# A decoder step on eight cores: x loaded in two halves, modulation blocks shared out 18, 28 and 18 over three rounds

### What is the reference?

```python
for l in range(DEPTH):                                     # DEPTH = 2, D = 1024, D_FF = 2816
    mods = (silu(c) @ w_ada[l] + b_ada[l]).reshape(B, 1, 9, D)
    sh, sc, g = mods[:, :, 0], mods[:, :, 1], mods[:, :, 2]
    f = swiglu(x * (1.0 + sc) + sh, w_ffn_in[l, 0], w_ffn_out[l, 0])
    x = layernorm(ALPHA * x + 0.5 * g * f, ln_g[l, 0], ln_b[l, 0])
    sh, sc, g = mods[:, :, 3], mods[:, :, 4], mods[:, :, 5]
    h = x * (1.0 + sc) + sh
    y = even_mixer(h) if l % 2 == 0 else odd_mixer(h)       # attention + retention, or short convolution
    x = layernorm(ALPHA * x + g * y, ln_g[l, 1], ln_b[l, 1])
    sh, sc, g = mods[:, :, 6], mods[:, :, 7], mods[:, :, 8]
    f = swiglu(x * (1.0 + sc) + sh, w_ffn_in[l, 1], w_ffn_out[l, 1])
    x = layernorm(ALPHA * x + 0.5 * g * f, ln_g[l, 2], ln_b[l, 2])
```

### What was edited?

x is loaded in two sets of four loads, of 512 of its 1024 columns each: the first ahead of modulation blocks 1 to 3, the second behind these and the first weight chunk. TensorE transposes the second set between the products of the first half. Of the 64 blocks behind the first eight, round 0 takes 18 (none in its first group, six in each other), round 1 28 (seven a group) and round 2 18, where it was 24, 24 and 16; quads 3 and 6 cross from one round into the next, and their two parts are joined in the fold. Weight chunks are asked for when chunk c begins, up to c + 3, where it was c + 4. The tables and small parameters are loaded and prepared behind round 0. Constants for cut modulation blocks, which no block used, are gone.

```diff
...
@@ -149,10 +149,10 @@
 
 def ada_after():
 
-    plan, i = {(0, 0, 1): (4, 5), (0, 0, 2): (6, 7)}, FIRST
-    for g in range(FG):
-        steps = {0: (4, 5, 6), 10: (0, 1, 2, 4)}.get(g, (0, 1, 2, 3, 4, 5, 6) if g < ROUNDS[0][1] else (0, 1, 2, 4, 5, 6))
-        for step in steps:
+    plan = {(0, 0, 1): (4, 5), (0, 0, 2): (6, 7)}
+    i = FIRST
+    for g in range(1, FG):
+        for step in (0, 1, 2, 3, 4, 5, 6) if ROUNDS[1][0] <= g < ROUNDS[1][1] else (0, 1, 2, 4, 5, 6):
             plan[(g, step // 4, step % 4)] = (i,)
             i += 1
     assert i == ADA_ITEMS
@@ -164,14 +164,41 @@
 
 def ada_used_after(g, step):
 
-    return max([FIRST] + [i + 1 for (h, q, k), items in ADA_AFTER.items() for i in items if (h, 4 * q + k) <= (g, step)])
-
-
-def fold_after(g, q, k):
-
-    done = ada_used_after(g, 4 * q + k - 1)
-    earlier = ada_used_after(g, 4 * q + k - 2)
-    return done // KT - 1 if done > FIRST and done % KT == 0 and earlier < done else None
+    return max([FIRST] + [i + 1 for (h, q, k), items in ADA_AFTER.items() for i in items if 0 < h and (h, 4 * q + k) <= (g, step)])
+
+
+def round_of(g):
+
+    return [r for r, (g0, g1) in enumerate(ROUNDS) if g0 <= g < g1][0]
+
+
+def sums_plan():
+
+    ends = {}
+    for (g, q, k), items in ADA_AFTER.items():
+        for i in items:
+            if i >= FIRST:
+                ends[(i // KT, round_of(g))] = (g, 4 * q + k, i)
+    return [(quad, r, g, step, i) for (quad, r), (g, step, i) in ends.items()]
+
+
+SUMS = sums_plan()
+ROUND_OF_ADA = {i: round_of(g) for (g, q, k), items in ADA_AFTER.items() for i in items}
+
+
...
 def out_tiles(n):
...
-NFIRST = CONST["sel_first"][1]
+NFIRST = CONST["fold"][1]
...
-                while next_w[0] < FREE_FROM + 6 and (WIDE_FROM if next_w[0] == NEW_SLOT else before_in_slot(next_w[0])) <= c + 1:
+                ahead = 0 if c < WIDE_FROM - 1 else 1
+                while next_w[0] < FREE_FROM + 6 and (WIDE_FROM if next_w[0] == NEW_SLOT else before_in_slot(next_w[0])) <= c + ahead:
...
             sp.dma_start(first_columns[:, :, :, :].rearrange("p t v c -> p (t v c)"), a["b_first"]).then_inc(ev("const_in"), 16)
-            for j in range(TT):
-                sp.dma_start(x[:, j, :], a["x_in"][j * 128:(j + 1) * 128, :]).then_inc(ev(f"x_in{j}"), 16)
+            def load_x(half):
+
+                w = slice(512 * half, 512 * half + 512)
+                for j in range(TT):
+                    sp.dma_start(x[:, j, w], a["x_in"][j * 128:(j + 1) * 128, w]).then_inc(ev("x_rest" if half else f"x_in{j}"), 16)
+
+            load_x(0)
+            for i in range(1, 4):
+                ada_load()
             load_chunk()
-            for i in range(1, FIRST):
+            load_x(1)
+            for i in range(4, FIRST):
                 ada_load()
             load_chunk()
             for i in range(ADA_RING):
                 ada_load()
+            load_chunk()
             ada_bias_load(1)
-            load_chunk()
-            sp.dma_start(const[:, NFIRST:], a["t_const"][:, NFIRST:]).then_inc(ev("tables_in"), 16)
-            for tile, name in ((fg_raw[:, :, :].rearrange("p t h -> p (t h)"), "w_fg"), (b_fg[:, :], "b_fg"),
-                               (conv_w[:, :, :].rearrange("p j t -> p (j t)"), "conv_w"),
-                               (conv_old[:, :, :, :].rearrange("p t s j -> p (t s j)"), "conv_in")):
-                sp.dma_start(tile, a[name]).then_inc(ev("params_in"), 16)
-            sp.dma_start(page_ids[:, :], a["pages_in"][0].partition_broadcast(128)).then_inc(ev("ids_in"), 16)
-
             for r, (g0, g1) in enumerate(ROUNDS):
                 for g in range(g0, g1):
                     for q in range(2):
                         w_refill(AT["in", 0, g, q])
                         for k in range(4):
-                            if fold_after(g, q, k) is not None:
-                                store_quad(fold_after(g, q, k))
+                            for n in sums_after(g, 4 * q + k - 1):
+                                if closes(n):
+                                    store_quad(SUMS[n][0])
                             for i in ADA_AFTER.get((g, q, k), ()):
                                 if i >= FIRST:
                                     ada_load()
-                    if g == 1:
+                    if g == ROUNDS[0][1] - 1:
...
             def ada(i):
 
                 into = ps[:, ada_bank(i), :]
-                first, last = (i % 4 == 0, i % 4 == 3) if i < FIRST else (i % KT == 0, i % KT == KT - 1)
...
+                if i < FIRST:
+                    first, last = i % 4 == 0, i % 4 == 3
                 else:
-                    pe.wait_ge(*ada_landed(i))
-                    for u in range(4):
-                        mm = pe.matmul(into[32 * u:32 * u + 32, :], columns(u), (first_ada[i] if i < FIRST else ada_w[i % ADA_RING])[:, u, :],
-                                       start=first, stop=last)
+                    first, last = i % KT == 0 or ROUND_OF_ADA[i - 1] < ROUND_OF_ADA[i], i in [v[4] for v in SUMS]
+                    if first:
+                        pe.wait_ge(ev("sums_copied"), STAGES + parts_of(i // KT - 2)[-1] + 1 if i // KT > 2 else STAGES)
+                pe.wait_ge(*ada_landed(i))
+                for u in range(4):
+                    mm = pe.matmul(into[32 * u:32 * u + 32, :], cond_act[:, 2 * (i % 4) + u // 2 if i < FIRST else i % KT, :],
+                                   (first_ada[i] if i < FIRST else ada_w[i % ADA_RING])[:, u, :], start=first, stop=last)
                 mm.then_inc(ev("ada_used"), 1)
 
...
             def fold(quad):
 
-                pe.wait_ge(ev("sums_copied"), quad + 2)
-                pe.matmul(ps[:, fold_bank(quad), :], cst("fold"), ada_sums[:, :], start=True, stop=True).then_inc(ev("folded"), 1)
+                n = parts_of(quad)
+                pe.wait_ge(ev("sums_copied"), STAGES + n[-1] + 1)
+                mm = pe.matmul(ps[:, fold_bank(quad), :], cst("fold"), ada_sums[:, :], start=True, stop=len(n) == 1)
+                if len(n) > 1:
+                    mm = pe.matmul(ps[:, fold_bank(quad), :], cst("fold"), ada_part[:, :], start=False, stop=True)
+                mm.then_inc(ev("folded"), 1)
+
+            def turn_x(j, half, bank):
+
+                for t in range(4):
+                    mm = pe.transpose(ps[:, bank, t * 128:(t + 1) * 128], x[:, j, (4 * half + t) * 128:(4 * half + t + 1) * 128], ident)
+                mm.then_inc(ev("turned"), 1)
 
...
@@ -844,18 +876,49 @@
             pe.wait_ge(ev("const_in"), 32)
             for j in range(TT):
                 pe.wait_ge(ev(f"x_in{j}"), 16)
-                if j >= 2:
-                    pe.wait_ge(ev("x_left"), j - 1)
-                    pe.wait_ge(ev("x_right"), j - 1)
-                turn_tile(0, j, 4 + 2 * (j % 2))
+                turn_x(j, 0, 4 + j)
             for i in range(1, 4):
                 ada(i)
             first_turn(0)
 
+            def first_products(q):
+
+                w = weights(AT["in", 0, 0, q])
+                tiles = range(4 * q, 4 * q + 4)
+                for k, col in enumerate((0, 256, 128, 384)):
+                    into = ps[:, 4 + k, :]
+                    if k == 0:
+                        for t in tiles:
+                            pe.wait_ge(ev("h_hi"), t + 1)
+                            for u, part in enumerate(w(t % 4 * 512, 128)):
+                                pe.matmul(into, part, big_hi[0][:, t, :], start=t + u == 0, stop=False)
+                        for t in tiles:
+                            pe.wait_ge(ev("h_lo"), t + 1)
+                            mm = pe.matmul(into, w(t % 4 * 512, 128)[0], big_lo[0][:, t, :], start=False, stop=t == KT - 1)
+                    else:
+                        for t in tiles:
+                            mm = parts(into, w(t % 4 * 512 + col, 128), (big_hi[0][:, t, :], big_lo[0][:, t, :]), t == 0, t == KT - 1)
+                            if (q, k, t) == (0, 3, 1):
+                                first_turn(1)
+                    if k == 3:
+                        mm.then_inc(ev("w_used"), 1)
+                    elif q == 1:
+                        mm.then_inc(ev("in_done"), 1)
+                    if q == 0:
+                        if k:
+                            pe.wait_ge(ev("x_right"), k)
+                        else:
+                            pe.wait_ge(ev("x_rest"), 16 * TT)
+                        turn_x(k, 1, 2)
+                    for i in ADA_AFTER.get((0, q, k), ()):
+                        ada(i)
+
+            first_products(0)
+            first_products(1)
...
             act.activation(cond_act[:, :, 0:3], cond[:, :, :], ACT.Silu).then_inc(ev("cond_ready"), 1)
-            for j in range(TT):
-                act.wait_ge(*late("turned", 0, 2 * j + 1))
-                act.activation(x_turned[:, 0:4, j * 128:(j + 1) * 128], ps[:, 4 + 2 * (j % 2), :].rearrange("p (t c) -> p t c", t=4),
+            for j in (0, 2):
```

(114 more changed lines are left out.)

147 lines of the change are left out of this document (52 added, 95 removed).

### What did one profiled run look like?

One profiled execution on the slowest core, in us unless ns is written; L12 is line 12 of the kernel. 1 busy time (PEld: TensorE's weight loads), 2 busy tenths in 40 slices (PEclk: granted clock), 3 DMA queues, 4 the chain that ended last, 5 costly groups with the idle time before them and its releaser, 6 DMA issues.

```text
span 1122.8 us, 11729 instructions; the slowest of 8 cores (1114.6 to 1122.8 us)
## 1 busy us (share of the span) xinstructions
PE 1039.6 (93%) x4797; PEld 679.5 (61%) x4797; DVE 618.7 (55%) x649; ACT 447.3 (40%) x456; POOL 22.1 (2%) x36
## 2 busy tenths in 40 slices
PE   3889899999999999997999799989999999978995
PEld 2546457866667766686887347756655665545663
DVE  1332122332222522355443567389999999989986
ACT  2222112112222221237224531157776776646773
POOL 0000000000000000000000200000000000000000
PEclk9799899999999999998999865699999999989998
DMA  9989976367785278463223724589999999999970
GB/s 268 336 276 331 293 252 232 113 228 287 289 290 210 75 299 294 169 177 122 104 84 103 264 112 150 184 279 323 327 345 328 344 337 335 325 342 308 339 280 11
DMA packets 42088, 274.14 MB, mean 244 GB/s; under 512 B 6300, under 2 KB 7004, under 8 KB 10804
## 3 DMA queue, kind: packets, MB, share of 16 engines
q1 hardware_dynamic: 39796, 260.76, 68.1%
q0 software_dynamic: 2240, 12.63, 3.5%
HBM read 271.93 MB, written 1.44 MB: 243 GB/s over the span
## 4 chain that ended last, share of the span: by engine, by line
PE 77%; DVE 9%; DMA 5%; ACT 4%; issue 2%; SPq 1%; DVEq 0%; ACTq 0%
PE ps L792 63%; PE ps L816 6%; DMA ada_w<-w_ada 5%; DVE w_lo L1585 3%; ACT w_hi L1251 2%; PE ps L1080 1%; PE ps L1155 1%; PE ps L1104 1%; PE ps L1108 1%; PE ps L831 1%; DVE x L2000 1%; DVE stats L2001 1%; PE ps L1121 1%; PE ps L1036 1%; PE ps L1130 0%
## 5 line engine op out<-in xcount | busy, mean ns | idle before, releaser
L1585 DVE TENSOR_TENSOR w_lo<-raw,w_hi 128x2048 fp32r<-128x2048 f32 x162 | 370.3, 2291 | 264.3 <-ACT w_hi L1251 263.6
L1251 ACT ACTIVATE w_hi<-raw 128x2048 fp32r<-128x2048 f32 x166 | 317.4, 1913 | 303.0 <-PE ps L792 271.2
L792 PE MATMUL ps<-w_hi,h_hi 128*68 128x512 f32 (+1 forms) x416 | 164.9, 396 | 7.5 <-DVE w_lo L1585 6.6
L792 PE MATMUL ps<-w_hi,h_lo 128*68 128x512 f32 (+1 forms) x416 | 163.8, 394 | 0.0
L792 PE MATMUL ps<-w_lo,h_hi 128*68 128x512 f32 (+1 forms) x416 | 163.4, 393 | 0.0
L792 PE MATMUL ps<-h_hi,w_hi 128*128 128x512 f32 x376 | 156.3, 416 | 0.0
L792 PE MATMUL ps<-h_hi,w_lo 128*128 128x512 f32 x376 | 147.7, 393 | 0.0
L792 PE MATMUL ps<-h_lo,w_hi 128*128 128x512 f32 x376 | 147.6, 393 | 0.0
L792 PEld LDWEIGHTS ps<-h_hi,w_hi 128*128 128x128 f32 x376 | 71.3, 190 | 70.8 <-issue 58.1
L816 PE MATMUL ps<-ada_w,cond_act 128*32 128x512 f32 x576 | 82.4, 649 | 28.1 <-DMA ada_w<-w_ada 28.1
L792 PEld LDWEIGHTS ps<-w_hi,h_hi 128*68 128x68 f32 (+1 forms) x416 | 62.6, 151 | 38.8 <-DVE w_lo L1585 7.3
(11 more groups left out here) (303 smaller groups left out, 989.3 us busy)
## 6 DMA issues: line engine op xcount, KB each, us to landing
raw<-w_all SPq DMA_DIRECT2D x166, 1024.0 KB, 13.6
ada_w<-w_ada SPq DMA_DIRECT2D x72, 1024.0 KB, 9.2
x<-x_in SPq DMA_DIRECT2D x4, 512.0 KB, 10.6
ada_bias<-b_ada SPq DMA_DIRECT2D x8, 256.0 KB, 4.8
m_lng<-ln_g POOLq DMA_DIRECT2D x5, 272.0 KB, 6.5
m_lnb<-ln_b POOLq DMA_DIRECT2D x5, 272.0 KB, 10.3
m_gate<-mods POOLq DMA_DIRECT2D x5, 264.0 KB, 5.5
decay<-t_decay SPq DMA_DIRECT2D x1, 1088.0 KB, 8.8
```

The source lines that it names most:

```text
L792: mm = pe.matmul(into, l, r, start=first and step == 0, stop=final and step == 2)
L1251: act.activation(w_hi[cut][:, :], raw[slot][:, :], ACT.Identity).then_inc(ev("hi_done"), 1)
L1585: dve.tensor_tensor(w_lo[cut][:, :], raw[slot][:, :], w_hi[cut][:, :].bitcast(F32), ALU.subtract).then_inc(ev("lo_dve"), 1)
```

### What were the times without the change?

| | |
|---|---|
| time, median of 3 runs | 1126.81 us |
| profiled execution: its own time, its span | 1125.21 us, 1122.8 us |
| busy share PE, DVE, ACT | 93%, 55%, 40% |
| one modulation block's product, 4 matmuls of 128x512 | about 1.0 us, or 3.7 us for 4 blocks in a row |
| one product of 128x512, full clock | 0.23 us from one to the next |
| w_lo of one chunk on VectorE, mean | 2.29 us |
| w_hi of one chunk on ScalarE, mean | 1.91 us |
| modulation block 3 landed | 29.66 us |
| first product with x, first of its second half | 36.51 us, 55.31 us |
| second turn of the sums | 52.08 us |
| last modulation block's product | 464.8 us |

### Did it help?

The kernel needs nearly the same time, 0.44% more.

Side by side with the kernel before on the same chips, the changed kernel takes 1130.17 us where that takes 1125.28 us: ratio 1.0044, interval 1.0032 to 1.0057. The profiled execution has a span of 1128.2 us on its slowest core, against 1122.8 us.

What follows compares the result with a forecast made beforehand. Up to about 200 us the one stream of loads bounds the kernel, behind that TensorE. Terms: 18 - 3 - 2 - 2 = 11 us gained, giving 1116 us, with 8 chances in 10 between 1107 and 1126 us.

Steps and rivals of the forecast that it cites:

- Both the waits for modulation blocks (11.1 us) and the lower clock with them (7 us) go: Round 0, 60 to 200 us: 7 MB less to load, over 20 us of load time, so both terms go, 18 us.
- The first products start 2 us sooner: Kernel start: block 3 lands some 6 us earlier, but VectorE scales four tiles before the first weight cut; 2 us sooner.
- The second half starts near 59 us instead of 55.3; charge 3 us: Second half of x: second turn at 52 us, then 4 us scaling and a 2.29 us cut; 3 us charged.
- Nothing else is charged to round 0: Round 0: beyond the 3 us at its second half and the folds' charge, the forecast listed no further cost there.
- Round 1, with seven blocks a group, costs 2 us more than its blocks, for its loads: Round 1: nine 1 MB loads in 28.5 us of products, 331 GB/s, the queue's best; full buffers at start, 2 us charged.
- The strong rival of the forecast: Round 1 repeats round 0's 11 us waits and 7 us clock, plus 5 us at start and folds: 1132 us; no chance given.
- Two more folds cost 2 us, wherever they stand: Folds of the two modulation quads now in two parts: one more fold each, 2 us charged together.
- The gain is passed on by the later stages: Stages behind the changed ones: they pass on the summed gain of 11 us.

### Why was the prediction wrong?

The main cause of the outcome: the change did take away the waits for modulation blocks, and lost all of it again to work that stood in the wrong place in the order of VectorE and ScalarE. With the second weight chunk cut ahead of the scaling, the gates loaded one group earlier, and the last block two steps earlier (shares 20, 28, 16), and everything else of the change left in, the kernel takes 1115.86 us, 0.9913 of the kernel before (0.9898 to 0.9928). As changed it takes 1130.17 us, 1.0044 of it (1.0032 to 1.0057). So these three places cost 14.3 us (1130.17 - 1115.86), more than the 9.4 us that the rest of the change brings (1125.25 - 1115.86, both measured side by side). The forecast had one of the three, at less than half its cost, and did not have the other two.

Point by point:

- *Both the waits for modulation blocks (11.1 us) and the lower clock with them (7 us) go, 18 us.* The mechanism was right, the size high. From 80 to 175 us TensorE is busy throughout, at the full clock; the stage from the second half to round 0's output is 23.0 us shorter on the slowest core, of which 7.3 us are six blocks fewer. That leaves 15.7 us. On the mean of the eight cores it leaves 11.8 us (19.1 - 7.3), since most of them had waited less than the slowest one (6.7 to 11.1 us).
- *The first products start 2 us sooner.* They start at 35.8 us instead of 36.5 on the slowest core, 0.7 us sooner, and 1.3 us sooner on the mean of the eight. w_lo of the first chunk is now cut behind the scaling, as forecast, and TensorE waits 6.5 us for it.
- *The second half starts near 59 us instead of 55.3; charge 3 us.* The mechanism was right and its size was less than half: it starts at 63.6 us, 8.3 us later, and the stage from the first products to it is 9.0 us longer. The step that failed is the time at which scaling could begin. The forecast had the second turn of the sums into columns at 52 us and scaling right behind it; in the trace the turn stands at 53.9, and scaling starts at 57.6 us, behind a fourth set of transposes and VectorE's copy of them. Scaling and cut themselves took the forecast 6 us (57.6 to 63.6). The idle time also took the clock down: the first eight products behind it took 3.78 us, the first column block 5.3 us where 2.5 was forecast, and 0.78 of the clock was granted from 60 to 80 us. With the second weight chunk cut in VectorE's idle time (49.4 to 51.7 us) the second half starts at 57.8 us and the kernel takes 1126.22 us, 3.95 us less.
- *Nothing else is charged to round 0.* A term was missing here. The diff moved the loads of the gate tiles from behind group 1 to behind group 3 and VectorE's halving of them from the end of group 2 to the end of group 3, so that nothing lies between. The last took 12.9 us to land, behind and beside weight chunks and tables on one queue; VectorE waited 9.8 us, TensorE 4.6 us behind it, and the output of round 0 grew from 43.3 to 49.2 us between its first and last high-high product. With the loads one group earlier that is 42.8 us and the kernel takes 1125.32 us, 4.85 us less. The Trainium skill says in "PSUM — Partial Sum Buffer", Engine vs sequencer instructions, that the queues of ScalarE and VectorE are strictly first in, first out. By that rule the halving holds up the weight cut written behind it, and the trace agrees: VectorE halves the two gates at 178.28 and 178.98 us, cuts w_lo at 179.58, and TensorE goes on at 181.83.
- *Round 1, with seven blocks a group, costs 2 us more than its blocks, for its loads.* The number came, by luck: 6.8 us longer, 4.9 us of them for four more blocks. But no wait for a block shows there, at 306 to 322 GB/s between 250 and 350 us. The forecast put nine loads into 28.5 us of products, 331 GB/s; in the trace a group takes about 31 us, and nine loads in that are 304 GB/s. Of the 2 us left, 1.0 is the second part of a fold, which the forecast had charged elsewhere, and 0.6 a wait for VectorE at the start of the round. The strong rival of the forecast, that round 1 would repeat round 0's waits, did not come true, though its time of 1132 us was close for another reason.
- *Two more folds cost 2 us, wherever they stand.* Their own price was right, 1.0 us each. The forecast left out that the last block now stands later. With two blocks more in the last group it follows step 6, and ScalarE cuts the output's first weight chunks only behind its product (472.76 us, where it was 465.5 before). The copy of the last sums stands behind these cuts, so TensorE waits 1.9 us for them and then, on seven of eight cores, runs at half the clock (0.63 us a product instead of 0.39). Round 2 and its output grew by 6.7 us, where two blocks and a fold explain 3.4 us. With the last block behind step 4 again and two blocks moved to the first group, the changed kernel takes 1127.84 us; beside the two other repairs that step brings 5.5 us. There round 2 and its output are 8.1 us shorter, 5.7 us beyond two blocks, and the rounds ahead of it 2.3 us longer.
- *The gain is passed on by the later stages.* Right: repairs one behind the other added up (8.8 us for two apart, 8.82 us together).

What the shares themselves bring was measured too: with the first two repairs and the old shares of 24, 24 and 16 the kernel takes 1122.26 us, with the same repairs and 20, 28 and 16 it takes 1115.86 us. That is 6.4 us for the shares, with one 4.9 us wait for a block and a clock of 0.86 back in the window of 150 to 175 us.

### What carries over to other kernels?

When a change moves loads or work to make one stage lighter, list for every engine that runs in order what now stands ahead of the instruction the critical engine waits for: a side task whose input comes late holds back an urgent one written behind it. Check each moved load against its first user, not only against the traffic it relieves. An idle gap ahead of a long run of products can cost twice, once as the gap and once as the half clock behind it: 7.0 us of wait here, then 3.78 us for eight products. And compare cores, not only the slowest: what the slowest core loses before a change (11.1 us of waits here) may be more than the others do (6.7 us at the least).

### What did the runs show of the hardware that had not been expected?

Short gaps were enough to lose the clock, but not every time. All eight cores of the changed kernel wait 1.91 or 1.92 us for the sums of the last fold. On seven of them some eight of the next products take 0.63 us each; on the eighth they take 0.39 to 0.40, and so they do on all eight cores of the kernel with the gates loaded one group earlier, behind the same wait. There TensorE waits 2.3 us for w_lo a little later, and seven to nine products of over 0.6 us follow that. Behind the 1.43 us waits of the kernels whose last block follows step 4, one product took 0.79 us and the rest 0.39 to 0.40. So the length of the wait alone does not tell what the clock does at 1.9 us, and what does stays open. The spacing in the slow stretches is 0.43 us against 0.23 us at the full clock, close to the two levels of 1.2 and 2.4 GHz. The Trainium skill names these two rates in "TensorE: Matmul & The Clock Gate", What's actually happening, and the trace agrees: its stretches of products stand either 0.43 or 0.23 us apart.

A load of 512 KB that was asked for just as round 0 ended took 12.9 us to land. From 171 to 178 us, while it was under way, the DMA engines were 0.94 busy and moved 202 GB/s; between 165 and 171 us they moved 313 GB/s at 0.99. That the gates' rows themselves are what moves slowly was not tried apart.
